# Whole 1,024-float rows in the DRAM buffers of a mixture-of-experts stage, stored and loaded in four column quarters

## What was changed

The DRAM buffers `h_rows` and `o_rows` are laid out as (block, 96 tokens, 1,024 floats) instead of (block, 128 partitions, 3, 256). A token's row is then one piece of 4 KB, and each of the 24 + 24 indirect DMAs that moved quarters becomes one of 6 + 6 that move whole rows; VectorE needs no indices of quarters. The SBUF tiles `out_rows` and `xgs` keep their quarters on four groups of partitions, so each store of `out_rows` and each load of `xgs` becomes four DMAs of 32 partitions x 3 rows x 256 floats (a quarter of the columns each), where it was one DMA of 128 partitions x 3 KB. The blocks are cleared from 96 partitions of 4 KB instead of 128 of 3 KB. The counts that semaphores are waited for follow.

```diff
-        zeros = at("zeros", 92928, [P, NG, 256])
+        zeros = at("zeros", 92928, [P, D])
...
-        rowf = at("rowf", 92160, [P, 4, 3, 4])
-        rowi = at("rowi", 92352, [P, 4, 3, 4], I32)
-        rowe = at("rowe", 92544, [P, 6])
+        rowf = at("rowf", 95040, [P, 4, 3])
+        rowi = at("rowi", 95104, [P, 4, 3], I32)
...
-        h_rows = nc.dram_tensor("h_rows", (NBLK, P, NG, 256), F32, kind="Internal").ap()
-        o_rows = nc.dram_tensor("o_rows", (NBLK + 1, P, NG, 256), F32, kind="Internal").ap()
-        h_parts, o_parts = (x.rearrange("b p r d -> (b p r) d") for x in (h_rows, o_rows))
+        h_rows = nc.dram_tensor("h_rows", (NBLK, CAP, D), F32, kind="Internal").ap()
+        o_rows = nc.dram_tensor("o_rows", (NBLK + 1, CAP, D), F32, kind="Internal").ap()
...
                         eng.wait_ge(sem("out_copied"), 2 * n + 2)
-                        eng.dma_start(o_rows[bass.ds(n, 1)].rearrange("b p r d -> p (b r) d"), out_rows[:, :, :])\
-                            .then_inc(sem("last_stored" if last else "out_stored"), 16)
+                        for j in range(4):
+                            eng.dma_start(o_rows[bass.ds(n, 1), :, 256 * j:256 * j + 256].rearrange("b (r t) d -> t (b r) d", t=32),
+                                          out_rows[32 * j:32 * j + 32, :, :]).then_inc(sem("last_stored" if last else "out_stored"), 16)
                     if q == 20 and not last:
 
-                        eng.wait_ge(sem("rows_moved"), 384)
+                        eng.wait_ge(sem("rows_moved"), 96)
                         eng.wait_ge(sem("xg_ready"), n + 1)
-                        eng.dma_start(xgs[:, :, :], h_rows[bass.ds(h_next, 1)].rearrange("b p r d -> p (b r) d")).then_inc(sem("xg_loaded"), 16)
+                        for j in range(4):
+                            eng.dma_start(xgs[32 * j:32 * j + 32, :, :],
+                                          h_rows[bass.ds(h_next, 1), :, 256 * j:256 * j + 256].rearrange("b (r t) d -> t (b r) d", t=32))\
+                                .then_inc(sem("xg_loaded"), 16)
...
-            nc.gpsimd.memset(zeros[:, :, :], 0.0).then_inc(sem("zeros_ready"), 1)
+            nc.gpsimd.memset(zeros[:, :], 0.0).then_inc(sem("zeros_ready"), 1)
...
-                eng.dma_start(h_rows[i], zeros[:, :, :]).then_inc(sem("cleared"), 16)
+                eng.dma_start(h_rows[i], zeros[0:CAP, :]).then_inc(sem("cleared"), 16)
...
-                for i in range(2):
-                    for j in range(4):
-                        nc.gpsimd.indirect_dma_start(h_parts, bass.IndirectOffsetOnAxis(ap=rowi[0:w, i, c, j:j + 1], axis=0),
-                                                     htok[0:w, c, 256 * j:256 * j + 256], None).then_inc(sem("rows_moved"), 16)
-
-            eng.wait_ge(sem("rows_moved"), 384)
-            eng.wait_ge(sem("last_stored"), 16)
-            for i in range(2):
+                for j in range(2):
+                    nc.gpsimd.indirect_dma_start(h_rows.rearrange("b p d -> (b p) d"), bass.IndirectOffsetOnAxis(ap=rowi[0:w, j, c:c + 1], axis=0),
+                                                 htok[0:w, c, :], None).then_inc(sem("rows_moved"), 16)
+
+            eng.wait_ge(sem("rows_moved"), 96)
+            eng.wait_ge(sem("last_stored"), 64)
+            for j in range(2):
                 for c, (t0, w) in enumerate(TB):
-                    for j in range(4):
-                        nc.gpsimd.indirect_dma_start(mixed[i][0:w, c, 256 * j:256 * j + 256], None, o_parts,
-                                                     bass.IndirectOffsetOnAxis(ap=rowi[0:w, 2 + i, c, j:j + 1], axis=0)).then_inc(sem("rows_moved"), 16)
+                    nc.gpsimd.indirect_dma_start(mixed[j][0:w, c, :], None, o_rows.rearrange("b p d -> (b p) d"),
+                                                 bass.IndirectOffsetOnAxis(ap=rowi[0:w, 2 + j, c:c + 1], axis=0)).then_inc(sem("rows_moved"), 16)
...
-                eng.wait_ge(sem("out_stored"), 16 * n + 16)
+                eng.wait_ge(sem("out_stored"), 64 * n + 16)
...
-            V.tensor_reduce(rowe[:, 0:3], s3(8), AXX, ALU.add)
-            chain(V.tensor_reduce(rowe[:, 3:6], s3(9), AXX, ALU.add))
-
-            quarter = iota[:, 0, 0:4].unsqueeze(1).to_broadcast([P, 6, 4])
-            to_h, to_o = (rowf[:, 2 * i:2 * i + 2].rearrange("p k c j -> p (k c) j") for i in range(2))
-            chain(V.scalar_tensor_tensor(out=to_h, in0=quarter, scalar=float(CAP), in1=rowe[:, :].unsqueeze(2).to_broadcast([P, 6, 4]),
-                                         op0=ALU.mult, op1=ALU.add))
-            chain(V.tensor_scalar(to_o, to_h, 4.0 * CAP + 1.0, None, ALU.add))
-            chain(V.tensor_scalar(to_h, to_h, 1.0, None, ALU.add))
-            V.tensor_copy(rowi.rearrange("p k c j -> p (k c j)"), rowf.rearrange("p k c j -> p (k c j)")).then_inc(sem("route_ready"), 1)
+            V.tensor_reduce(rowf[:, 0, :], s3(8), AXX, ALU.add)
+            chain(V.tensor_reduce(rowf[:, 1, :], s3(9), AXX, ALU.add))
+            chain(V.tensor_scalar(rowf[:, 2:4, :], rowf[:, 0:2, :], float(CAP), None, ALU.add))
+            V.tensor_copy(rowi[:, :, :], rowf[:, :, :]).then_inc(sem("route_ready"), 1)
```

More of the change, by code:

```diff
@@ L424, in _ @@
                     eng.wait_ge(sem("zeros_ready"), 1)
-                    eng.dma_start(o_rows[NBLK], zeros[:, :, :]).then_inc(sem("out_stored"), 16)
+                    eng.dma_start(o_rows[NBLK], zeros[0:CAP, :]).then_inc(sem("out_stored"), 16)
             def expert_piece(e, q):
@@ L561, in _ @@
             norm_add("norm_f", 0)
-            nc.gpsimd.memset(zeros[:, :, :], 0.0).then_inc(sem("zeros_ready"), 1)
+            nc.gpsimd.memset(zeros[:, :], 0.0).then_inc(sem("zeros_ready"), 1)
             eng.wait_ge(sem("zeros_ready"), 1)
             for i in range(NBLK):
-                eng.dma_start(h_rows[i], zeros[:, :, :]).then_inc(sem("cleared"), 16)
+                eng.dma_start(h_rows[i], zeros[0:CAP, :]).then_inc(sem("cleared"), 16)
             for i in range(NE, NBLK):
-                eng.dma_start(o_rows[i], zeros[:, :, :]).then_inc(sem("cleared"), 16)
+                eng.dma_start(o_rows[i], zeros[0:CAP, :]).then_inc(sem("cleared"), 16)
             norm_add("norm_b", KD - 1)
@@ L1791, in _ @@
             V.tensor_tensor(s3(10), pslot[:, :, :], con("row0").rearrange("p (c e) -> p c e", e=NE), ALU.add)
-            V.tensor_scalar(s3(7), pslot[:, :, :], 2 * CAP + 0.5, None, ALU.is_gt)
             chain(V.tensor_scalar(s3(8), pslot[:, :, :], CAP + 0.5, None, ALU.is_gt))
-            chain(V.scalar_tensor_tensor(out=s3(6), in0=s3(8), scalar=-float(CAP), in1=pslot[:, :, :], op0=ALU.mult, op1=ALU.add))
-            chain(V.scalar_tensor_tensor(out=s3(6), in0=s3(7), scalar=-float(CAP), in1=s3(6), op0=ALU.mult, op1=ALU.add))
@@ L1796, in _ @@
-            V.tensor_scalar(s3(11), s3(6), 64.5, None, ALU.is_gt)
             chain(V.tensor_tensor(s3(8), s3(8), ovf[:, 3, 0:NE].unsqueeze(1).to_broadcast([P, 3, NE]), ALU.mult))
             chain(V.tensor_tensor(s3(10), s3(10), s3(8), ALU.add))
-            V.scalar_tensor_tensor(out=s3(11), in0=s3(6), scalar=32.5, in1=s3(11), op0=ALU.is_gt, op1=ALU.add)
-            chain(V.scalar_tensor_tensor(out=s3(10), in0=s3(10), scalar=4.0, in1=s3(6), op0=ALU.mult, op1=ALU.subtract))
-            chain(V.scalar_tensor_tensor(out=s3(10), in0=s3(11), scalar=-95.0, in1=s3(10), op0=ALU.mult, op1=ALU.add))
@@ L1857, in expert @@
                     if half == 1 and last:
-                        eng.wait_ge(sem("rows_moved"), 768)
+                        eng.wait_ge(sem("rows_moved"), 192)
                         eng.wait_ge(sem("x_rows"), 6)
@@ L1870, in expert @@
                     eng.wait_ge(pieces_used, PER * n + PRE + EXP_GU)
-                    eng.wait_ge(sem("xg_loaded"), 16 * n + 16)
+                    eng.wait_ge(sem("xg_loaded"), 64 * n + 64)
                     V.transpose(xg[:, :, :].rearrange("p r n -> p (r n)"), xgs[:, :, :].rearrange("p r n -> p (r n)")).then_inc(sem("xg_ready"), 1)
```

## What the kernel has to compute

```python
logits = jnp.einsum('nd,de->ne', x, w_router, preferred_element_type=jnp.float32)
top_val, top_idx = lax.top_k(logits, TOP_K)             # 2 of 8
gates = jax.nn.softmax(top_val, axis=-1).astype(x.dtype)
...
def run_block(args):
    toks, e = args
    return swiglu(x_pad[toks], w_gu[e], w_down[e])
...
return jnp.sum(out[dest_orig].reshape(n, TOP_K, d) * gates[..., None], axis=1)
```

## Where the time went without the edit

| what | value |
|---|---|
| median of 3 runs | 1496.84 us (1490.55 to 1496.85) |
| profiled execution, own time | 1496.84 us |
| its span | 1495.1 us |
| TensorE busy | 1426.4 us, 95% |
| VectorE / ScalarE / GpSimd busy | 454.3 / 308.0 / 124.2 us |
| DMA | 470.37 MB, mean 315 GB/s |
| expert stage | from 604.8 us to the end |

### One profiled run, no edit

One profiled execution on the slowest core, in us unless ns is written; L12 is line 12 of the kernel. 1 busy time (PEld: TensorE's weight loads), 2 busy tenths in 40 slices (PEclk: granted clock), 3 DMA queues, 4 the chain that ended last, 5 costly groups with the idle time before them and its releaser, 6 DMA issues.

```text
span 1495.1 us, 35625 instructions
## 1 busy us (share of the span) xinstructions
PE 1426.4 (95%) x16137; PEld 863.5 (58%) x16137; DVE 454.3 (30%) x958; ACT 308.0 (21%) x555; POOL 124.2 (8%) x165
## 2 busy tenths in 40 slices
PE   6998989999989988999999999999999999999798
PEld 5885689999988747335335345345345344344245
DVE  5774566665567753101001010010010010010031
ACT  5434554443444345100000000000000000000000
POOL 0111240000000143500000000000000000000500
PEclk9998999999999999999999999999999999999899
DMA  9636868544653417799999999999999999999993
GB/s 328 211 100 191 290 217 303 170 136 128 199 207 131 145 56 305 303 368 417 419 418 418 419 418 418 418 409 417 415 413 418 409 419 418 406 418 412 362 405 131
DMA packets 162090, 470.37 MB, mean 315 GB/s; under 512 B 10128, under 2 KB 102416, under 8 KB 133008
## 3 DMA queue, kind: packets, MB, share of 16 engines
q1 hardware_dynamic: 153584, 438.62, 75.5%
q0 software_dynamic: 8352, 29.43, 5.5%
HBM read 450.32 MB, written 17.69 MB: 313 GB/s over the span
## 4 chain that ended last, share of the span: by engine, by line
PE 86%; DVE 6%; ACT 3%; issue 2%; DMA 2%; SPq 0%; POOL 0%; POOLq 0%; DVEq 0%; ACTq 0%
PE psum L1047 39%; PE psum L1087 19%; PE psum L331 7%; PE psum L332 7%; PE psum L333 7%; DVE wlo L327 2%; PE psum L763 1%; ACT whi L323 1%; PE psum L689 1%; PE psum L698 1%; PE psum L824 1%; DVE rs L1459 1%; DVE rs_a L1459 1%; DMA xT<-in_xT 0%; DMA vraw_a<-in_cache_a_v 0%
## 5 line engine op out<-in xcount | busy, mean ns | idle before, releaser
L1047 PE MATMUL psum<-wexp,xg 128*32 128x512 f32 (+1 forms) x6144 | 582.0, 541 | 8.6 <-issue 8.6
L1047 PEld LDWEIGHTS psum<-wexp,xg 128*32 128x32 f32 x6144 | 199.6, 110 | 385.1 <-issue 383.6
L1087 PE MATMUL psum<-wexp,act 128*32 128x256 f32 x5376 | 291.5, 379 | 0.0
L1851 DVE TENSOR_TENSOR am<-sg,psum 128x512 f32<-128x512 f32 (+1 forms) x48 | 26.9, 616 | 768.3 <-PE psum L1047 768.3
L1087 PEld LDWEIGHTS psum<-wexp,act 128*32 128x32 f32 x5376 | 174.7, 110 | 117.1 <-issue 3.1
L331 PE MATMUL psum<-hh,whi 128*128 128x288 f32 x704 | 216.0, 307 | 8.9 <-DVE hl L1430 5.5
L332 PE MATMUL psum<-hl,whi 128*128 128x288 f32 x704 | 209.7, 298 | 0.0
L333 PE MATMUL psum<-hh,wlo 128*128 128x288 f32 x704 | 209.5, 298 | 0.0
L327 DVE TENSOR_TENSOR wlo<-raw,whi 128x2048 fp32r<-128x2048 f32 (+1 forms) x66 | 140.3, 2127 | 75.8 <-ACT whi L323 75.7
L331 PEld LDWEIGHTS psum<-hh,whi 128*128 128x128 f32 x704 | 134.4, 191 | 16.0 <-DVE hl L1430 6.0
L332 PEld LDWEIGHTS psum<-hl,whi 128*128 128x128 f32 x704 | 134.5, 191 | 1.3
(11 more groups left out here) (298 smaller groups left out, 1017.1 us busy)
## 6 DMA issues: line engine op xcount, KB each, us to landing
wexp<-in_w_moe SPq DMA_DIRECT2D x224, 1024.0 KB, 13.5
wexp<-in_w_moe SPq DMA_DIRECT2D x128, 768.0 KB, 11.8
raw<-in_w_gu_dense SPq DMA_DIRECT2D x22, 1024.0 KB, 5.2
wexp<-in_w_moe SPq DMA_DIRECT2D x32, 512.0 KB, 13.3
raw<-in_w_qkv_a SPq DMA_DIRECT2D x12, 1024.0 KB, 10.1
raw<-in_w_down_dense SPq DMA_DIRECT2D x16, 704.0 KB, 4.6
raw<-in_w_q_b SPq DMA_DIRECT2D x6, 1024.0 KB, 5.2
keys_a<-in_cache_a_k SPq DMA_DIRECT2D x20, 256.0 KB, 3.7
```

The source lines that it names most:

```text
L1047: ins = nc.tensor.matmul(ps[NG * part + r][32 * j:32 * j + 32, 0:wd], xg[:, r, 32 * k:32 * k + 32], wexp[:, q % RING, wd * j:wd * j + wd], ...
L1087: ins = nc.tensor.matmul(ps[6 + r // 2][32 * j:32 * j + 32, 256 * (r % 2):256 * (r % 2) + 256], act[:, r, 32 * kk:32 * kk + 32], wexp[:, q ...
L1851: V.tensor_tensor(am[:, r, 0:wd], sg[:, r, 0:wd], ps[NG + r][:, 0:wd], ALU.mult).then_inc(sem("gated_up"), 1)
```

## Measured

Run time went up by 0.62%.

The changed kernel takes 1506.07 us (median of 6 runs, 1500.69 to 1509.59) against 1496.28 us before (6 runs, 1490.55 to 1499.83): the ratio is 1.0062, 95% interval 1.0042 to 1.0083. It is slower by 9.8 us. Over 23 runs of the changed kernel the median is 1504.43 us (1497.92 to 1509.59), and 22 further runs of the kernel before have 1495.26 us, so the gap is 9 to 10 us. The profiled execution has a span of 1506.6 us, 11.5 us more than before.

A forecast was written before the change was run, and what follows sets the result against it. TensorE was taken to bound the expert stage, with the DMA engines only just keeping up. Savings were worth nothing and the added 4.5 us stayed within the weights' 11 us lead, so the sum was 0: 1497 us, between 1490 and 1505 us.

The forecast's parts named there:

- the price of a move: Expert stage, stores and loads: a 384 KB move is 0.95 us at 414 GB/s; each was estimated to take 0.3 us more.
- 15 moves: Expert stage: 8 stores and 7 loads, each with three more issues; 15 x 0.3 = 4.5 us, within the lead.
- The lead of the weights: Expert stage: weights run some 11 us ahead of TensorE, so what delays them by less costs nothing.
- The ring of 12 pieces: Weight pieces in the expert stage: about 27 us of TensorE's work; a piece lands 15.0 us after its issue.
- The rival that came near: Stores and loads: DMAs on 32 partitions run slower and use up the lead of 11 us; slower had chance 0.17.
- half the rate: Milder size of the slower case: 15 x 0.95 = 14 us for the moves, about 1500 us; slower in all 0.17.
- The price at a quarter: Larger size of the slower case: 2.8 us more per move, 42 us less 11 us lead, about 1528 us; slower 0.17.
- The wait of SyncE for the scatter: SyncE waits 10.6 us once while TensorE stays busy; the wait was to go, worth nothing at the end.
- The earlier gather: Gather ends earlier, but VectorE already idles 16.16 us after its additions until TensorE releases it: worth nothing.
- The pause of TensorE in the last expert: TensorE's one pause in the expert stage, 8.55 us, put down to issue in code left alone: kept.

## Afterwards

### Why the prediction was wrong

The kernel was forecast at 1497 us, unchanged within half a per cent, and took 1506.07 us against 1496.28 us.

**The main cause.** Each expert's tokens are loaded to `xgs` by four DMAs onto 32 neighbouring partitions each, instead of one onto 128. While they are written, the DMA rate falls, in one profiled load from 415 to 333 GB/s over 16 us, a loss of 3.2 us. Over the 40 us behind each of six loads the rate averages 384.5 GB/s, where the same kernel with its load as one DMA has 408.2: 2.3 us for a load (2.6 us against the kernel before, with 410.8). The weight stream, which TensorE needs at nearly the full rate, falls behind. Two kernels show it. The changed kernel with its load as one DMA of 128 partitions again, and all else as changed, took 1494.27 us (ratio to the kernel before 0.9992, 0.9973 to 1.0010). The kernel before with only its loads cut into four of 32 neighbouring partitions took 1506.38 us (ratio 1.0104, 1.0070 to 1.0138).

**The step that failed: the price of a move.** I took 0.3 us more for each of 15 moves, an estimate with no row behind it, 4.5 us in all, which would have stayed within the weights' lead. A store cost nothing that the trace shows (419 GB/s while four of them pass), but a load cost 2.3 us on average and 3.2 us in the stretch at 333 GB/s, some eight to eleven times the estimate: 16 to 18 us for the 7 loads, by averages of 2.3 and 2.6 us. Pricing stores and loads alike was the second half of the mistake.

**The lead of the weights: the rule held, its size was rough.** The ring of 12 pieces holds 27 us of TensorE's work and a piece landed after about 15 us, so I gave the weights 11 us of lead (27 - 15 is 12) and said that a delay below it costs nothing. The rule held: a piece landed after 12.5 us in the second expert and after 22.9 us in the fifth, and from the second to the fifth each expert still took its 108.4 to 108.6 us. Then the lead was gone, and the sixth and seventh took 111.8 and 111.9 us, 3.4 us more each. The size was off: in the changed kernel's first expert a piece landed after 8.9 us, and TensorE began to wait when it landed after 25 us, so the landing grew by 16 us before a wait. So the sum is only rough: 16 to 18 us of loss less 11 us of lead is 5 to 7 us, near the 7 us that the waits cost TensorE, but less the 16 us by which the landing grew it would be 0 to 2 us, and these runs do not settle which. That 3.2 us for each load would give 7 x 3.2 - 11 = 11 us, near the 9.8 us measured, is luck: the other loads cost less, and the 8.6 us by which the expert stage grew hold 1.7 us in the first expert that are no wait for weights.

**The rival that came near.** I had named slower by DMAs on 32 partitions as the strongest way to the other side, with two sizes: half the rate, 0.95 us more per move and about 1500 us, and a quarter, 2.8 us more and 1528 us. The price at a quarter lies near what a load cost, but I charged 15 moves and only the 7 loads pay. The condition was wrong as I worded it too: DMAs on 32 partitions that are not neighbours cost nothing that the runs can tell. The range ended at 1505 us; a range with the loads at a quarter of the rate, 7 x 2.8 less 11 us, would have reached about 1505.4 us, just short of the 1506.07 us.

**Partitions, not numbers or run lengths.** With three DMAs per move, each on all 128 partitions with 1 KB runs, the kernel took 1492.31 us (ratio 0.9988, 0.9968 to 1.0008). With four load DMAs that each take every fourth partition it took 1495.48 us (1.0008, 0.9985 to 1.0032) and the rate stayed at 416 GB/s, where the same four DMAs on neighbouring partitions had 358. So neither more issues nor shorter runs are the main cause, but which partitions a DMA writes together. The Trainium skill, "SBUF — State Buffer", section "Door 1: The DMA port swizzle", states that partitions 0 to 31 lie behind 8 of SBUF's 16 DMA ports, and that 0 to 63 reach no more ports. By its map every fourth partition reaches all 16, and so do partitions 0 to 95. The traces agree with it for every fourth partition (416 GB/s) but not for 0 to 95: with three of its four load DMAs on those, the changed kernel dipped to 351 GB/s and took 1502.58 us (ratio 1.0046, 1.0026 to 1.0066), not clearly less than with blocks of 32. Nor do they agree in symmetry: loads into neighbouring partitions dip, stores out of them do not. By its port count a load of 384 KB at half the rate would cost one more 0.95 us, worked out with the 415 GB/s of the trace; that is an estimate by the page, and the traces have 2.3 us on average. The measurement decides: the whole stream loses more than the load's own bytes at half the rate. That the ports are the mechanism is not shown by these runs; that neighbouring partitions are the condition, among loads of 32 partitions, is.

**What held.** The wait of SyncE for the scatter, 10.6 us, went and was worth nothing: with it gone, and the loads whole, the kernel took 1494.27 us, as before. The earlier gather was worth nothing either, since VectorE still idles for 19.94 us behind its additions. The pause of TensorE in the last expert stayed (7.83 us for 8.55 us).

**Left open.** Why the loads slow the stream by more than their own bytes, and why a load with three of its DMAs on partitions 0 to 95 costs as much as one on blocks of 32. That load also keeps one DMA on 32 neighbours and the 4 KB pitch in DRAM, and neither was tried apart. The 1 KB runs, pitch included, may add about 0.4 us to a load (384.5 GB/s with them, 388.2 with 3 KB, over 40 us, one profile each).

### What to carry to other kernels

When the DMA engines run at their ceiling beside a bound TensorE, price a small transfer by what it does to the stream around it: look at GB/s in the stretch where it lands, since the busy share stays at 1.02 to 1.03, and at the growth of the landing time from one round to the next. If a load must be cut into several DMAs, cut it so that each still spreads over all partitions (by columns, or every fourth partition), not into blocks of neighbouring partitions; here that was shown for loads of 384 KB in a stream of 415 GB/s, and DMAs on partitions 0 to 95 were no better than blocks. A lead in a ring hides such a loss for some rounds and then no longer, so multiply the price by the rounds before comparing it with the lead.

### What the runs showed of the hardware

- Loads into 32 neighbouring partitions, four DMAs in a row, brought the total rate from 415 to between 333 and 358 GB/s over 16 us, and to 384.5 to 389.0 GB/s on average over 40 us, for 408 to 412 without them; stores out of 32 neighbouring partitions left it at 419 GB/s.
- Four DMAs on every fourth partition kept 416 GB/s, with 3 KB on each partition.
- Three load DMAs on partitions 0 to 95 and one on the last 32 dipped to 351 GB/s over 16 us, 385.0 on average over 40 us.
- The busy share of the DMA engines stayed at 1.02 to 1.03 in stretches at 333 GB/s and at 419 GB/s.
- With the pieces landing late, issuing itself gets slow: the four stores took SyncE 1.85 us in the second expert and 6.95 us in the seventh of the changed kernel. Whether this adds to the loss was not tried.
